# Two token tiles instead of one summed from fetched expert rows, one of them after an fp32 sweep over all experts

## The chip, the core and the metric

The kernel runs on one core of a Trainium2 chip. The metric is the device time of one launch in microseconds, median of the runs. The engines are TensorE (matrix products, results into eight PSUM banks), VectorE, ScalarE, GpSimd and SyncE; in the profile they stand as PE, DVE, ACT, POOL and SP, with PEld for TensorE's loads of weights. Each has its own instruction queue, which it works off in order; they meet through semaphores. SyncE issues nearly all plain DMAs, GpSimd all indirect ones (gathers and scatters by a list of places).

## What is computed

Two transformer-like blocks over 512 tokens of width 1024 in fp32. The change touches only the expert part of the first block. Each token picks, for each of 8 heads, 16 of 16,384 experts, so 128 in all; expert e has a row `u[e]` and a row `v[e]` of 1024 numbers:

```python
q = (xb @ wq).reshape(t, PEER_HEADS, 2, PEER_DQ // 2)
s = jnp.einsum('thpd,hpkd->thpk', q, subkeys).astype(jnp.float32)
s_top, i_top = lax.top_k(s, K)
cand = (s_top[:, :, 0, :, None] + s_top[:, :, 1, None, :]).reshape(t, PEER_HEADS, K * K)
c_top, c_idx = lax.top_k(cand, K)
...
e = i1 * N_KEYS + i2
g = jax.nn.softmax(c_top, axis=-1)
ue = jnp.take(u, e, axis=0)
ve = jnp.take(v, e, axis=0)
act = jax.nn.gelu(jnp.einsum('thkd,td->thk', ue, xb).astype(jnp.float32), approximate=False)
return jnp.einsum('thk,thkd->td', (g * act).astype(xb.dtype), ve)
```

## The kernel before

The 512 tokens are four tiles of 128 (TT = 4). The 16,384 experts are 128 keys of 128 experts each (N_KEYS). The stages in order of time:

- **Scoring** (`scores_*`): queries, then the fp32 scores of all subkeys for all four tiles.
- **The hidden pass** (`hidden_*`): for every key j the 128 rows of u (512 KB, `u_raw`, four buffers) arrive, are split by ScalarE into a float32r part `u_high` and by VectorE into the rest `u_low`, and TensorE forms 3 x 8 products of 128 x 128 with 512 columns, the four tiles' normed tokens `xn`. ScalarE applies the gelu, SyncE stores tiles 1 to 3 to `hidden_scratch` and tile 0 to `units_scratch`. VectorE's splits run two keys ahead of TensorE: split j + 2 waits for the products of key j - 1. So everything is computed for all 16,384 experts, chosen or not.
- **Choice and gates**, in the background of the hidden pass: the generators `choose_*` and `gates_*` are advanced a piece or two at each key (`pace(j)`). VectorE finds the top sixteens tile by tile. For two tiles ("added") GpSimd scatters the gates into `gates_scratch` by 256 indirect DMAs of 128 numbers that add in memory (`add_gates`, L1412), a head of 16 at a time, each head waiting until the tile's previous one has landed. For one tile ("built") the gates are made by TensorE from one-hot matrices. The last tile needs only lists of places.
- **The value pass** (`combine_*`): 64 steps of two keys. The v rows (1 MB a step) and hidden values times gates are split in the same way, and TensorE adds 3 x 2 products of 512 columns for each of three tiles (DENSE = 3) and two halves, 36 a step. The first tile has no products: GpSimd fetches for each of its 128 slots a unit (the hidden value, L1704) and a row of v (L1697) into 8 row buffers, and VectorE adds the row times unit and gate to x (`add_row`, L1824), some 2.17 a step between steps 3 and 61 (`rows_by`).
- The second block (`two_*`) follows, with its own weights.

The order on every engine is the order in which these Python functions write it. VectorE's adds of rows stand between its splits, so a row that has not arrived holds the splits behind it. GpSimd's queue is written by `clear_gates`, `add_gates` and `combine_pool`, one after another.

Of the kernel before, what the change touches and what calls it, by code (L numbers as in the profile page):

```python
# [9 lines left out]
U32 = mybir.dt.uint32  # L10
# [68 lines left out]
class Signals:  # L79


    def __init__(self, nc):
        self.tensor_step, self.scalar_step, self.vector_step, self.pool_step = semaphores(
            nc, "tensor_step scalar_step vector_step pool_step")
# [30 lines left out]
        self.gates_added = semaphores(nc, " ".join(f"gates_added{i}" for i in range(ADDED)))  # L115
# [87 lines left out]
class Machine:  # L203
    def __init__(self, nc, dram):
        self.nc, self.dram = nc, dram
        self.s = s = Signals(nc)
        self.pe = Lane(nc.tensor, s.tensor_step)
# [806 lines left out]
DENSE = TT - 1  # L1014
# [6 lines left out]
ADDED, BUILT = 2, 2  # L1021
TA = ADDED * P
# [8 lines left out]
CLEARED, CLEARINGS = 1024, 32  # L1031
# [11 lines left out]
CHOICE_STEPS = HP // 2 + PEER_HEADS // 2  # L1043

# [3 lines left out]
def pace(j):  # L1048
    return 1 + j % 2 if j < 52 else 2


def tile_of(i):

    return (i + 1) % TT
# [7 lines left out]
class Peer:  # L1062
    def __init__(self, m, keep):
# [5 lines left out]
        self.slot_gate = {i: region.tensor(f"slot_gate{i}", [P, HK], F32) for i in range(ADDED)}  # L1069
        self.slot_place = {i: region.tensor(f"slot_place{i}", [P, HK], U32) for i in range(ADDED)}  # L1070

        self.chosen = [region.tensor(n, [P, P], dtype) for n, dtype in (("key1", F16), ("key2", F16), ("gate", F32))]
        assert region.at <= keep.rows_at + 36864
# [4 lines left out]
        self.u_raw_at = keep.stream_at - U_RAW * KT * P * 4  # L1078
# [27 lines left out]
        hot_end = region.at  # L1106

        at_raw, at_pairs = Region(nc, self.u_raw_at), Region(nc, keep.stream_at)
        self.u_raw = [at_raw.tensor(f"u_raw{i}", [P, KT, P], F32) for i in range(U_RAW)]
        self.u_high = [at_pairs.tensor(f"u_high{i}", [P, KT, P], F32R) for i in range(U_PAIRS)]  # L1110
        self.u_low = [at_pairs.tensor(f"u_low{i}", [P, KT, P], F32R) for i in range(U_PAIRS)]
        self.hidden = [at_pairs.tensor(f"hidden{i}", [P, T], F32) for i in range(OUTS)]
        assert at_pairs.at <= keep.stream_at + WeightStream.BYTES
# [45 lines left out]
def scores_sync(m, keep, p):  # L1159
# [242 lines left out]
def add_gates(m, p):  # L1402
# [1618 lines left out]
```

## Time and profile before

| | us |
|---|---|
| median of 3 runs | 1982.29 |
| range of the runs | 1980.86 to 1982.42 |
| span of the profiled execution | 1979.5 |
| TensorE busy | 1954.4 |
| VectorE busy | 1212.9 |
| GpSimd busy | 875.7 |
| hidden pass, start to end in the profile | 379 to 1094 |
| value pass | 1094 to 1616 |

The profile is one execution; its times count from the first instruction. The span is 2.8 us under the median of the runs, which also holds what lies around it. TensorE's records overlap, since matmuls are pipelined: the cost of one is the distance from start to start, not its duration.

### The profile page before, as it was taken

How to read it: one execution, taken by the hardware profiler on the slowest of the kernel's cores; microseconds unless marked ns; L12 is line 12 of the kernel's file. 1: busy time of each engine (PE TensorE's matmuls, PEld its weight loads, DVE VectorE, ACT ScalarE, POOL GpSimd, SP SyncE). 2: the span in 40 equal slices, each digit the busy share in tenths (PEclk: the TensorE clock that was granted, in tenths of full speed). 3: DMA queues.
4: the chain of work that ended last, by engine and by line, in shares of the span. 5: the costliest groups of instructions: out<-in, count | busy, mean ns of one | idle time of the engine just before them, and what ended most of it. 6: DMA issues, size and time to landing. Idle time of an engine off the chain costs nothing.

```text
span 1979.5 us, 23758 instructions
## 1 busy us (share of the span) xinstructions
PE 1954.4 (99%) x9127; PEld 1586.5 (80%) x9127; DVE 1212.9 (61%) x2188; ACT 728.8 (37%) x1057; POOL 875.7 (44%) x595
## 2 busy tenths in 40 slices
PE   8999999999999999999999999999999999999999
PEld 6777888888888766888888878888888888787787
DVE  3455442499999774222223588888888874795344
ACT  4345432232333344222223333333333334635452
POOL 1000000006878888887700677777787600720000
DMA  7543333146666667866657799999999923332122
GB/s 245 169 136 121 124 111 127 43 142 146 147 147 144 139 118 199 244 146 146 148 183 253 249 373 355 381 373 349 363 375 359 387 75 96 86 88 62 44 95 85
DMA packets 178592, 374.91 MB, mean 189 GB/s; under 512 B 56880, under 2 KB 92208, under 8 KB 169008
## 3 DMA queue, kind: packets, MB, share of 16 engines
q1 hardware_dynamic: 109264, 277.03, 41.0%
q0 software_dynamic: 64000, 84.12, 16.5%
q10 hardware_dynamic: 5216, 12.26, 1.7%
q8 instruction: 72, 1.18, 0.2%
q14 instruction: 40, 0.33, 0.1%
HBM read 312.38 MB, written 60.95 MB: 189 GB/s over the span
## 4 chain that ended last, share of the span: by engine, by line
PE 95%; DVE 3%; ACT 1%; issue 1%; DMA 0%; SPq 0%; DVEq 0%; ACTq 0%
PE bank L1558 35%; PE bank L329 18%; PE bank L331 17%; PE bank L330 17%; PE bank L1438 1%; PE bank L2237 1%; PE bank L1184 1%; PE bank L2217 1%; PE bank L548 1%; PE bank L2226 1%; PE bank L569 0%; DVE mix L919 0%; PE bank L419 0%; DVE v_low L1813 0%; PE bank L604 0%
## 5 line engine op out<-in xcount | busy, mean ns | idle before, releaser
L1412 POOL DMA_INDIRECT gates_scratch<-slot_gate,slot_place x256 | 441.5, 1725 | 299.4 <-DVE slot_place L1379 205.6
L1558 PE MATMUL bank<-xn_low,u_high 128*128 128x512 f32 x1024 | 410.3, 401 | 0.0
L1558 PE MATMUL bank<-xn_high,u_high 128*128 128x512 f32 x1024 | 399.9, 391 | 0.0
L1558 PE MATMUL bank<-xn_high,u_low 128*128 128x512 f32 x1024 | 398.6, 389 | 0.0
L1609 DVE TENSOR_TENSOR u_low<-u_raw,u_high 128x1024 fp32r<-128x1024 f32 x128 | 156.4, 1223 | 265.1 <-ACT u_high L1580 264.7
L329 PE MATMUL bank<-v_high,w_high 128*128 128x512 f32 x768 | 299.3, 390 | 1.4 <-DVE v_low L1813 1.4
L330 PE MATMUL bank<-v_low,w_high 128*128 128x512 f32 x768 | 299.1, 390 | 0.0
L331 PE MATMUL bank<-v_high,w_low 128*128 128x512 f32 x768 | 299.1, 389 | 0.0
L322 DVE TENSOR_TENSOR weights_low<-weights_raw,weights_high 128x1024 fp32r<-128x1024 f32 (+1 forms) x105 | 127.7, 1217 | 228.2 <-ACT weights_high L311 228.2
L1704 POOL DMA_INDIRECT row_unit<-units_scratch,slot_place x128 | 175.1, 1368 | 145.8 <-DMA units_scratch<-hidden 107.1
L1697 POOL DMA_INDIRECT row<-in_peer_v,row_places x128 | 188.7, 1474 | 82.4 <-DVE x L1824 48.9
L1558 PEld LDWEIGHTS bank<-xn_high,u_high 128*128 128x128 f32 x1024 | 192.2, 188 | 40.3
L1558 PEld LDWEIGHTS bank<-xn_low,u_high 128*128 128x128 f32 x1024 | 194.2, 190 | 34.8
L1558 PEld LDWEIGHTS bank<-xn_high,u_low 128*128 128x128 f32 x1024 | 192.3, 188 | 34.7
L1596 ACT ACTIVATE hidden<-bank 128x512 f32<-128x512 f32 x128 | 76.5, 598 | 381.5 <-PE bank L1558 376.9
L1760 ACT ACTIVATE v_high<-v_raw 128x2048 fp32r<-128x2048 f32 x64 | 122.8, 1918 | 207.2 <-PE bank L331 202.7
L311 ACT ACTIVATE weights_high<-weights_raw 128x1024 fp32r<-128x1024 f32 (+1 forms) x105 | 109.2, 1041 | 182.9 <-PE bank L331 177.3
L1813 DVE TENSOR_TENSOR v_low<-v_raw,v_high 128x2048 fp32r<-128x2048 f32 x64 | 146.5, 2289 | 48.1 <-ACT v_high L1760 48.1
L329 PEld LDWEIGHTS bank<-v_high,w_high 128*128 128x128 f32 x768 | 144.2, 188 | 32.4 <-DVE v_low L1813 2.2
L1824 DVE SCALAR_TENSOR_TENSOR x<-row,row_weight,x 128x1024 f32<-128x1024 f32 x128 | 164.2, 1282 | 7.1
L331 PEld LDWEIGHTS bank<-v_high,w_low 128*128 128x128 f32 x768 | 144.2, 188 | 29.9
L330 PEld LDWEIGHTS bank<-v_low,w_high 128*128 128x128 f32 x768 | 144.2, 188 | 29.5
(344 smaller groups left out, 3046.7 us busy)
## 6 DMA issues: line engine op xcount, KB each, us to landing
u_raw<-in_peer_u SPq DMA_DIRECT2D x128, 512.0 KB, 4.1
v_raw<-in_peer_v SPq DMA_DIRECT2D x64, 1024.0 KB, 7.6
weights_raw<-in_w_in SPq DMA_DIRECT2D x62, 512.0 KB, 3.6
hidden_scratch<-hidden SPq DMA_DIRECT2D x128, 192.0 KB
hidden_in<-hidden_scratch SPq DMA_DIRECT2D x32, 768.0 KB, 11.7
gates_scratch<-nothing POOLq DMA_DIRECT2D x32, 512.0 KB, 2.9
gate_in<-gates_scratch SPq DMA_DIRECT2D x32, 512.0 KB, 7.3
weights_raw<-in_w_out SPq DMA_DIRECT2D x16, 512.0 KB, 3.7
```

Source lines behind the costliest of these rows:

```text
L322: dve.engine.tensor_tensor(st.part(st.low[n % st.PAIRS], n), st.part(st.raw[n % st.RAW], n), st.part(st.high[n % st.PAIRS], n).bitcast(F32 ...
L329: engine.matmul(out, lh, rh, start=first, stop=False)
L330: engine.matmul(out, lh, rl, start=False, stop=False)
L331: return engine.matmul(out, ll, rh, start=False, stop=last)
L1412: pool.engine.indirect_dma_start(gates, bass.IndirectOffsetOnAxis(p.slot_place[t][:, i:i + 1], 0), p.slot_gate[t][:, i:i + 1], None, compu ...
L1558: step = pe.engine.matmul(m.bank[b][:, :], left[:, k, :], right[:, k, :], start=(done == 0), stop=(done == 3 * KT - 1))
L1609: dve.engine.tensor_tensor(p.u_low[j % U_PAIRS][:, :, :], p.u_raw[j % U_RAW][:, :, :], p.u_high[j % U_PAIRS][:, :, :].bitcast(F32), ALU.su ...
L1697: pool.engine.indirect_dma_start(p.row[i % ROWS][:, :], None, values, bass.IndirectOffsetOnAxis(p.row_places[:, i:i + 1], 0)).then_inc(s.r ...
L1704: pool.engine.indirect_dma_start(p.unit[:, i:i + 1], None, units, bass.IndirectOffsetOnAxis(p.slot_place[DENSE][:, i:i + 1], 0)).then_inc( ...
L1760: act.engine.activation(p.v_pair[n % 2][0][:, :, :], p.v_raw[n % 2][:, :, :], ACT.Copy).then_inc(s.v_high, 1)
L1813: v.tensor_tensor(low[:, :, :], p.v_raw[n % 2][:, :, :], high[:, :, :].bitcast(F32), ALU.subtract).then_inc(s.v_low, 1)
L1824: v.scalar_tensor_tensor(out=keep.x[:, 0, :], in0=p.row[i % ROWS][:, :], scalar=p.row_weight[:, i:i + 1], in1=keep.x[:, 0, :], op0=ALU.mul ...
```

## The change

Now two of the four tiles are summed from fetched rows (FETCHED = 2), tiles 0 and 1, and only tiles 2 and 3 have products in the value pass: 24 a step instead of 36.

- **A sweep in fp32 for tile 0**, between scoring and hidden pass (`sweep_*`). GpSimd first adds `xn_high` and `xn_low` of tile 0 into `first_xn` (`join_first`). Then 32 times: four keys of u (2 MB, three buffers) arrive, TensorE forms 8 fp32 matmuls of 512 columns (four keys of 128 experts), ScalarE applies the gelu, SyncE stores 256 KB to `first_units_scratch`. Beside it VectorE does three tiles' choice and the top sixteens of the fourth (67 of 73 pieces), ahead of its first u_low.
- **The hidden pass** covers tiles 1 to 3 only: the same 3072 products with 384 columns instead of 512. Its generators of the background advance at half the pace (`pace`).
- **Tile 0's rows during the hidden pass**: `first_rows_pool` fetches the 128 units and rows into three row buffers, after the gate additions; VectorE adds them from key 18 to key 117 (`first_rows_by`), 1.28 a key.
- **One added tile instead of two** (tile 2): 128 scatters, in one chain, and half of the clearing before them. The gates' input of the value pass halves. Tile 3 is built, tile 1's rows are fetched and added in the value pass as tile 0's were before. The choice goes through the tiles in the order 2, 0, 3, 1.

The core of the diff:

```diff
+FETCHED = 2
+DENSE = TT - FETCHED
-COMBINE_BANKS = (4, 5, 6, 7, 0, 1)
+COMBINE_BANKS = (5, 6, 0, 1)
+FIRST_ROWS = 3
+ADDED, FIRST, BUILT, SECOND = 0, 1, 2, 3
+TILES = (2, 0, 3, 1)
-CLEARED, CLEARINGS = 1024, 32
+CLEARED, CLEARINGS = 1024, 16
+CHOSEN_EARLY = 1 + (TT - 1) * CHOICE_PIECES + CHOICE_STEPS
+FIRST_ADD, LAST_ADD = 18, 118
...
+def first_rows_pool(m, p):
...
+    pool.wait_ge(s.gates_placed, 2)
+    pool.wait_ge(s.sweep_summed, SWEEPS)
+    for i in range(2):
+        pool.wait_ge(s.sweep_stored[i], USED + 16 * SWEEPS // 2)
+    for i in range(UNITS):
+        fetch_unit(i)
+    for i in range(HK):
+        if i + UNITS < HK:
+            fetch_unit(i + UNITS)
+        fetch_row(i)
...
+def sweep_tensor(m, keep, p, background):
+    pe, s = m.pe, m.s
+    pe.wait_ge(s.first_joined, 1)
+    for q in range(SWEEPS):
+        b, at = EARLY_BANKS[q % 4], sweep_buffer(q)
+        pe.wait_ge(s.sweep_arrived[at], USED + 16 * KEYS_AT_ONCE * (q // SWEEP_BUFFERS + 1))
+        m.await_bank(b)
+        out = m.bank[b][:, :].rearrange("p (j a) -> p j a", j=KEYS_AT_ONCE)
+        for k in range(KT):
+            step = pe.engine.matmul(out, p.first_xn[:, k, :], p.sweep[at][:, :, k, :], start=k == 0, stop=k == KT - 1)
...
-                step = pe.engine.matmul(m.bank[b][:, :], left[:, k, :], right[:, k, :], start=(done == 0), stop=(done == 3 * KT - 1))
+                step = pe.engine.matmul(m.bank[b][:, 0:TU], left[:, k, :], right[:, k, P:T], start=(done == 0), stop=(done == 3 * KT - 1))
...
+    dve.wait_ge(s.sweep_summed, SWEEPS - 1)
     split(0)
+    dve.wait_ge(s.sweep_summed, SWEEPS)
     split(1)
     yield
+    added = 0
     for j in range(N_KEYS):
         if j + 2 < N_KEYS:
             split(j + 2)
...
+        while added < first_rows_by(j):
+            add_row(added)
+            added += 1
...
         for half, t in HALF_TILES:
-            if t:
+            if t >= FETCHED:
```

On **GpSimd**, the end of the gate additions and what stands behind them, in the program before (each DMA row is one instruction or as many as its x says; `row_...` are row buffers, `row_unit` the units):

```order
L1412 DMA gates_scratch<-slot_gate_100,slot_place_102 4194304x1 [waits gates_added1]
L1412 DMA gates_scratch<-slot_gate_100,slot_place_102 4194304x1 x15
L1697 DMA row_154<-in_peer_v,row_places 128x1024 [waits gates_built,gates_stored,places_ready]
L1697 DMA row_155<-in_peer_v,row_places 128x1024
L1697 DMA row_162<-in_peer_v,row_places 128x1024
L1704 DMA row_unit<-units_scratch,slot_place_171 128x1 [waits hidden_stored0,hidden_stored2,hidden_stored1,u_low,hidden_summed]
L1704 DMA row_unit<-units_scratch,slot_place_171 128x1 x7
L1697 DMA row_174<-in_peer_v,row_places 128x1024
```

The same place on GpSimd in the changed program:

```order
L1463 DMA gates_scratch<-slot_gate_99,slot_place_101 2097152x1 [waits gates_added]
L1463 DMA gates_scratch<-slot_gate_99,slot_place_101 2097152x1 x15
L1476 DMA first_unit<-first_units_scratch,slot_place_102 128x1 [waits x_arrived3,ident_arrived,sweep_summed,gates_placed]
L1476 DMA first_unit<-first_units_scratch,slot_place_102 128x1 x8
L1482 DMA first_row_135<-in_peer_v,first_places 128x1024
L1476 DMA first_unit<-first_units_scratch,slot_place_102 128x1
L1482 DMA first_row_155<-in_peer_v,first_places 128x1024
L1476 DMA first_unit<-first_units_scratch,slot_place_102 128x1
L1482 DMA first_row_156<-in_peer_v,first_places 128x1024
L1476 DMA first_unit<-first_units_scratch,slot_place_102 128x1
L1482 DMA first_row_135<-in_peer_v,first_places 128x1024 [waits rows_added]
```

Behind the last head of additions nothing waited for GpSimd before but the value pass; now the first tile's units and rows stand there, a unit ahead of each row, and the fourth row waits until VectorE has added the first.

On **VectorE**, in the middle of the hidden pass before (u_low is the split of a key's u rows, hot and gate_stage are the one-hot work of the built tile):

```order
L1609 TENSOR_TENSOR u_low_140<-u_raw_135,u_high_137 128x1024 [waits u_high]
L1609 TENSOR_TENSOR u_low_141<-u_raw_136,u_high_138 128x1024 [waits u_high]
L1489 TENSOR_TENSOR hot_1_129<-every_key,key_103 128x2048
L1492 TENSOR_TENSOR hot_130<-every_key,key_104 128x2048 [waits hot_parts]
L1504 SCALAR_TENSOR_TENSOR gate_stage<-bank,gate_stage 128x128x2 [waits gates_moved,vector_step]
```

and at keys 16 to 21 of the hidden pass in the changed program:

```order
L1741 TENSOR_TENSOR u_low_151<-u_raw_142,u_high_148 128x1024 [waits u_high]
L1749 TENSOR_TENSOR first_unit<-first_unit,slot_gate_100 128x8 [waits units_arrived0]
L1753 SCALAR_TENSOR_TENSOR x<-first_row_135,first_unit,x 128x1024 [waits rows_arrived5,row_weighed]
L1741 TENSOR_TENSOR u_low_149<-u_raw_143,u_high_146 128x1024 [waits u_high]
L1753 SCALAR_TENSOR_TENSOR x<-first_row_155,first_unit,x 128x1024 [waits rows_added,rows_arrived6]
L1741 TENSOR_TENSOR u_low_150<-u_raw_144,u_high_147 128x1024 [waits u_high]
L1753 SCALAR_TENSOR_TENSOR x<-first_row_156,first_unit,x 128x1024 [waits rows_added,rows_arrived7]
L1741 TENSOR_TENSOR u_low_151<-u_raw_145,u_high_148 128x1024 [waits u_high]
```

Between the splits, on which TensorE's next keys wait, there are now adds that wait for the landing of a fetched row. The first of them stands behind the split of key 20.

## Rows read from the trace of the kernel before

**Rows 1.** The page, part 1: busy us, share of the span, instructions.

```profile
PE 1954.4 (99%) x9127; PEld 1586.5 (80%) x9127; DVE 1212.9 (61%) x2188; ACT 728.8 (37%) x1057; POOL 875.7 (44%) x595
```

**Rows 2.** Windows by stage: its length, then as the columns' row says.

```profile
core 0: us, PE busy (x) PEld busy (x) DVE busy (x) ACT busy (x) POOL busy (x), PEclk, DMA share, GB/s
345.00:379.00 34.00, 34.00 (x217) 30.58 (x216) 11.18 (x14) 8.21 (x12) 0.00 (x0) 1.00 0.05 16
379.00:1094.00 715.00, 715.00 (x3207) 570.54 (x3207) 420.53 (x1113) 239.12 (x338) 444.80 (x259) 1.00 0.65 162
1094.00:1616.00 522.00, 520.62 (x2296) 430.58 (x2295) 420.14 (x337) 173.86 (x112) 360.50 (x253) 1.00 0.90 344
1616.00:1979.50 363.50, 355.47 (x1830) 289.37 (x1828) 211.42 (x423) 166.55 (x304) 47.57 (x44) 1.00 0.25 76
```

**Rows 3.** Timeline, PE: start us, us, instruction; 256 columns, then 512.

```profile
1629.20 0.28 PE L329 MATMUL bank<-weights_high,h_high 128*128 128x256 f32 x1
1629.32 0.28 PE L330 MATMUL bank<-weights_low,h_high 128*128 128x256 f32 x1
...
1759.56 0.39 PE L329 MATMUL bank<-h_high,weights_high 128*128 128x512 f32 x1
1759.79 0.39 PE L330 MATMUL bank<-h_low,weights_high 128*128 128x512 f32 x1
```

**Rows 4.** Chain that ended last: start us, us, what; fp32, 512 columns.

```profile
1753.68 0.86 PE bank L2247 x2
```

**Rows 5.** Windows, one tile's choice: all engines, then u_low on DVE alone.

```profile
453.75:518.05 64.30, 64.30 (x286) 53.27 (x285) 62.86 (x233) 21.32 (x27) 52.60 (x29) 1.00 0.65 144
...
453.75:518.05 64.30, 14.61 (x13) 1.00 0.65 144
```

**Rows 6.** Timeline, POOL: first additions of heads of 16, two early, two late.

```profile
454.62 1.95 POOL L1412 DMA_INDIRECT gates_scratch<-slot_gate,slot_place  x1 [205.63 <-DVE slot_place L1379]
488.95 1.55 POOL L1412 DMA_INDIRECT gates_scratch<-slot_gate,slot_place  x1 [2.60 <-DMA gates_scratch<-slot_gate,slot_place]
...
926.28 1.55 POOL L1412 DMA_INDIRECT gates_scratch<-slot_gate,slot_place  x1 [1.68 <-DMA gates_scratch<-slot_gate,slot_place]
958.11 1.55 POOL L1412 DMA_INDIRECT gates_scratch<-slot_gate,slot_place  x1 [2.53 <-DMA gates_scratch<-slot_gate,slot_place]
```

**Rows 7.** Windows, POOL alone: additions twice, then unit and row fetches.

```profile
480.00:680.00 200.00, 164.16 (x90) 1.00 0.64 145
830.00:970.00 140.00, 112.57 (x73) 1.00 0.65 145
1101.30:1581.50 480.20, 359.99 (x253) 1.00 0.94 362
```

**Rows 8.** Waits of the value pass: us in total, times, longest us.

```profile
POOL row L1697 <- DVE x L1824: 48.9, 18, 5.7
```

**Rows 9.** Lines L1697, L1704, L1697's first three: ns min/median/max.

```profile
L1697 POOL DMA_INDIRECT row<-in_peer_v,row_places x128: 933/1432/2361, 990.2 to 1580.1; - x128
...
DMA to landing us min/median/max: 4.3/9.6/14.5
...
L1704 POOL DMA_INDIRECT row_unit<-units_scratch,slot_place x128: 940/1032/3030, 1101.3 to 1547.1; - x128
...
L1697 POOL DMA_INDIRECT row<-in_peer_v,row_places x3: 980/1022/1315, 990.2 to 992.8; - x3
...
DMA to landing us min/median/max: 4.9/6.7/6.7
```

**Rows 10.** Windows, 140 us of the value pass.

```profile
1260.00:1400.00 140.00, 140.00 (x619) 115.93 (x619) 114.64 (x84) 47.12 (x27) 103.98 (x74) 1.00 0.95 366
```

**Rows 11.** The page, part 5: xcount | busy us, mean ns | idle before.

```profile
L1609 DVE TENSOR_TENSOR u_low<-u_raw,u_high 128x1024 fp32r<-128x1024 f32 x128 | 156.4, 1223 | 265.1 <-ACT u_high L1580 264.7
L1813 DVE TENSOR_TENSOR v_low<-v_raw,v_high 128x2048 fp32r<-128x2048 f32 x64 | 146.5, 2289 | 48.1 <-ACT v_high L1760 48.1
L1824 DVE SCALAR_TENSOR_TENSOR x<-row,row_weight,x 128x1024 f32<-128x1024 f32 x128 | 164.2, 1282 | 7.1
```

More of the change, by code:

```diff
@@ L1174, in scores_tensor @@
                        [(g % 2) * 4 + i for i in range(4)], lambda i: query_ready(m, 4 * g + i))
-    next(hidden)
     pe.wait_ge(s.subkeys_arrived, 16)
@@ L1219, in scores_vector @@
             v.tensor_copy(p.query[:, 4 * g + i, :], m.bank[(g % 2) * 4 + i][:, :]).then_inc(s.query_dve, 1)
-    next(hidden)
     for t in range(TT):
@@ L1399, in clear_gates, with join_first @@
         pool.engine.dma_start(part, b.nothing[:, :]).then_inc(s.gates_cleared, 16)
+def join_first(m, p):
+    pool, s = m.pool, m.s
+    pool.wait_ge(s.multiplied, m.stream.summed("wq3", 3))
+    high, low = p.xn_high[:, :, 0:P].bitcast(F32), p.xn_low[:, :, 0:P].bitcast(F32)
+    pool.engine.tensor_tensor(p.first_xn[:, :, :], high, low, ALU.add).then_inc(s.first_joined, 1)
 def add_gates(m, p):
@@ new lines, in sweep_scalar @@
+def sweep_scalar(m, keep, p, background, hidden):
+    act, s = m.act, m.s
+    for q in range(SWEEPS):
+        if q == SWEEPS - 1:
+            next(hidden)
+        act.wait_ge(s.sweep_summed, q + 1)
+        if q >= 2:
+            act.wait_ge(s.sweep_stored[q % 2], USED + 16 * (q // 2))
+        act.engine.activation(p.sweep_units[q % 2][:, :, :], m.bank[EARLY_BANKS[q % 4]][:, :].rearrange("p (j a) -> p j a", j=KEYS_AT_ONCE),
+                              ACT.Gelu).then_inc(s.sweep_out, 1)
+        for _ in range(pieces_in_sweep(q)):
+            next(background, None)
@@ L1524, in hidden_sync, with sweep_vector @@
+def sweep_vector(m, keep, p, background, hidden):
+    for _ in range(CHOSEN_EARLY):
+        next(background, None)
+    next(hidden)
 def hidden_sync(m, keep, p, following):
     sp, s = m.sp, m.s
-    def load(j):
-        if j >= U_RAW:
-            sp.wait_ge(s.u_low, j - U_RAW + 1)
-        sp.engine.dma_start(p.u_raw[j % U_RAW][:, :, :], m.dram["peer_u"][j]).then_inc(s.u_arrived[j % U_RAW], 16)
-    sp.wait_ge(s.gates_cleared, 16 * CLEARINGS)
-    for j in range(U_RAW):
-        load(j)
@@ L1660, in combine_sync @@
     yield
-    for t in range(ADDED):
-        sp.wait_ge(s.gates_added[t], 16 * HK)
+    sp.wait_ge(s.gates_added, 16 * HK)
     load_gated(0)
@@ L2901, in tensor_program @@
     mixing_tensor(m, keep, b)
+    scores_tensor(m, keep, b, p)
+    behind = background()
+    sweep_tensor(m, keep, p, behind)
     combining = combine_tensor(m, keep, p)
-    hidden = hidden_tensor(m, keep, p, background(), combining)
-    scores_tensor(m, keep, b, p, hidden)
-    for _ in hidden:
-        pass
+    hidden_tensor(m, keep, p, behind, combining)
     next(combining)
```

255 lines of the change are left out of this document (171 added, 84 removed).

## The prediction

> **What bounds the kernel now.** I read the busy shares of the page first, then the windows by stage with the granted clock, then GpSimd's and TensorE's order of time. TensorE is busy 99% of the span, VectorE 61%, GpSimd 44% [rows 1]. By stage [rows 2]: scoring ends at 379 us; the pass over all experts' u rows (the hidden pass) runs to 1094, 715 us; the value pass (combine) to 1616, 522 us; the second block follows. TensorE is granted 1.00, its 2.4 GHz level, throughout, and in both passes it has practically no idle time. So today only TensorE's instruction count matters. But the value pass also has its DMA engines busy 90% of the time at 344 GB/s, and GpSimd fetches its rows there for 360 us. These are the next bounds, and the change leans on both.
>
> **TensorE's own sum.** A float32r product of 512 columns costs 0.226 us (2304 of them in the 520.6 us of the value pass, [rows 2]; 0.23 from start to start in [rows 3]); one of 256 columns costs 0.12 [rows 3]. By the straight line between them, 384 columns cost 0.173. The hidden pass keeps its 3072 products but goes from 512 to 384 columns: 3072 x 0.053 = 163 us less, so 552 instead of 715 (that still holds the gate matmuls and the 21 us beyond 3072 x 0.226). The value pass drops a third of 2304 products: 768 x 0.226 = 174 us less, so 347. New is the fp32 sweep of 32 x 8 = 256 matmuls of 512 columns. An fp32 matmul of that shape stands as two records that take 0.86 together [rows 4], so 220 us. It is never hidden, since the hidden pass stands behind it on TensorE. Balance: 220 - 163 - 174 = -117 us. If only TensorE counted, the hidden pass would end at 379 + 220 + 552 = 1151 and the value pass at 1498.
>
> **The sweep.** 67.1 MB of u in 220 us is 305 GB/s, plus 8.4 MB of units stored: 343 GB/s, under the 366 at a 0.95 share in [rows 10]. Each load has two sweeps' time (13.8 us) to land. GpSimd's sum of xn_high and xn_low runs beside the scoring matmuls, where GpSimd is idle [rows 2]. VectorE's choice of experts moves into the sweep: a tile takes 64.3 us, of which 14.6 are u_low, so 50 [rows 5]; three and three quarters tiles end near 380 + 188 = 568, before 599, so it costs nothing. Bounds of the sweep: 220 to 240.
>
> **The row chain on GpSimd, where the gain goes.** The first tile's rows are new work in the hidden pass, and all of them wait in one queue behind the gate additions. (1) The places of the added tile are ready 50 us after the scores, at 430. (2) 128 additions instead of 256, but in a single chain: 16 of them and the wait for their landing take 34.3 us with VectorE busy (454.62 to 488.95) and 31.8 with it idle (926.28 to 958.11) [rows 6]; over long stretches it is 2.22 us each (90 in 200 us) and 1.92 (73 in 140) [rows 7]. Some 63 go by 568, the other 65 at about 2.05 us: the end is near 701, bounds 687 (all at 31.8) and 715 (all at 2.22). (3) Nine unit fetches stand before the first row. In the value pass 253 fetches took 480.2 us less 48.9 of waiting for VectorE: 1.7 us each [rows 7, 8]. So 15 us, and the row lands 6.7 us after its issue, as the three did at the median that were fetched under light DMA load [rows 9]: 723, bounds 700 to 745.
>
> VectorE asks for row 0 at key 18. Its queue then holds the u_low splits of key 21 on, and TensorE waits for those. At 4.15 us a key (24 x 0.173) TensorE has done keys 0 to 20 at 599 + 87 = 686. Row 0 at 723, one add (1.28) and one split (1.22, [rows 11]) release it at 726: **a new stall of 40 us** (15 to 60). After that 107 keys: TensorE needs 444 + 21 = 465. GpSimd needs for 1.28 rows a key, each with one unit fetch, 1.28 x 3.4 = 4.36 us a key. Two engines of almost one rate that hold only three row buffers between them lose some: I allow 2%, 9 us. VectorE's 1.22 + 1.28 x 1.28 + some 0.6 of gate work a key fits. The hidden pass ends at 726 + 465 + 9 = 1200, against 1094: **+106 us** (bounds +60 to +190).
>
> Here the Trainium skill speaks against the change: SBUF — State Buffer, section "SBUF: two separate sides", says that GpSimd writes DMA descriptors through a port pair that VectorE holds exclusively in certain operations, so GpSimd's DMAs wait for VectorE. The trace agrees: 34.3 against 31.8 us for 16 additions, and fetches of 0.94 us at best with medians of 1.03 and 1.43 [rows 6, 9]. Without this lock (0.94 + 0.3 per fetch) the rows would never hold TensorE after the stall, and the pass would end some 10 to 20 us earlier; the sum above goes by the loaded rows.
>
> **The value pass.** TensorE's 347 us are out of reach. GpSimd still has 125 rows and 128 units to fetch from the moment the hidden pass is over: it began 7 us after, and the 253 fetches take 431 without waits. With 10 us for the last landing [rows 9] and two more steps (11) that is 459. DMA: a step moves 1.05 MB of values, 2.17 rows of 0.52 and 0.52 of hidden values and gates, 2.71 MB (2.97 before). At 366 GB/s over a 0.95 share [rows 10] the limit is 385, so 7.0 us in 59 steps plus 5 at 5.4: 442. VectorE: 2.29 + 2.17 x 1.28 [rows 11] + an estimated 1.3 for gating and low parts (half of 2048 elements a group at the u_low rate) = 6.4 a step, 405 over the 64, and 1 us more a step of waiting for ScalarE: 465. Three floors at 442 to 465; I take 460 (bounds 420, with fetches at their medians and VectorE free of waits, and 490, if they do not overlap well). **-62 us** against 522. DMA: Bandwidth & Descriptors, section "Where 436 GB/s comes from", of the Trainium skill says that between HBM and SBUF about 358 GB/s bind; the trace has 366 over 140 us, so the measurement decides, but by the page the value pass would last 475.
>
> **Sum.** The profiled execution: 1979.5 + 106 - 62 = 2023.5. The median of the runs is 2.8 above the span, so 2026.
>
> **Rivals.** *A, the row chain is no bound (faster).* If GpSimd is quick now that VectorE is less loaded, and the three floors of the last stage are loose, the stall shrinks to 15 and the value pass takes 425: (1152 + 15) + 425 = 1592 against 1616, 24 less, and with no stall at all 39 less: 1943 to 1958. For it: fetches at their medians, 1.03 and 1.43 us, with 0.3 between, take 1.53 and not 1.7 us each, and VectorE is less loaded in the later additions. Against: the first rows cannot start before 687 even at the best rate seen. It decides if row 0 lands before 690. *B, three buffers are too few (slower).* With eight buffers under full DMA load a row took 9.6 us at the median to land [rows 9]. Three buffers then turn once in 9.6 + 1.3 for the add + 1.7 for a unit fetch, 12.6 us, 4.2 a row, 538 us for 128 rows against 435: +100, 2126; half of it at 8 us landing, 2075. For it: the hidden pass moves 1.4 MB a key, 337 GB/s, nearly the rate of the value pass. Against: at most three rows queue, not eight. *C, both half* (hidden pass ends at 1175, value pass 440): 1982, no change. *D, the sweep drags* (TensorE's clock falls to its other level under fp32, or loads come late). Up to 35 us of it would only take the place of the stall, since the row chain does not hang on TensorE; the case is inside the forecast's range.
>
> **Chances.** Forecast 2026 (own range 1985 to 2065) 0.60, A 0.17, B 0.17, C 0.06. 8 in 10 need 1960 to 2105. A change under 0.2%, 4 us, could not be told from none: faster 0.18, same 0.05, slower 0.77.
>
> **What would show it.** TensorE: the fp32 sweep 218 to 225 us in 512 records at a granted 1.00; one idle stretch of 20 to 60 us near key 21, released by u_low, before it a row add waiting for a row's landing; 4.2 to 4.5 us a key after it. GpSimd: additions end 687 to 715, then fetches without pause to about 1150. Hidden pass over at 1180 to 1220, value pass 440 to 480 with TensorE under 80% busy in it. Wrong if the value pass falls under 425, if row 0 lands by 690, or if rows arrive slower than one in 3.8 us.

## The result: 3.4% slower, and the profile after

The changed kernel takes **2049.44 us** (median of 4 runs, 2044.61 to 2054.40) against 1982.3 for the kernel before on the same chip: a ratio of 1.0342, 95% interval 1.0322 to 1.0362. The forecast was 2026. The profiled execution has a span of 2053.1 us against 1979.5, so 73.6 us are to be explained, and the forecast for this execution was 2023.5.

The busy shares of the page answer to [rows 1]: TensorE went from 99% to 92%, and VectorE and GpSimd do more. Below it stand rows of the page's slices, 51.3 us each.

```profile
PE 1884.6 (92%) x8871; PEld 1527.0 (74%) x8871; DVE 1333.9 (65%) x2330; ACT 723.0 (35%) x1089; POOL 935.7 (46%) x708
...
PE   8999999999999329999999998888888889999999
...
PEclk9999999999999769999999999999999999999999
...
DMA  6521231799987439999999998999999962232122
```

There are two places in which TensorE is short of work: slices 13 and 14 (counted from 0), where it stands, and the value pass, from slice 24, where it is 80 to 90% busy for nine slices. The windows by stage, with the same columns as [rows 2], put numbers to both:

```profile
379.00:599.00 220.00, 220.00 (x519) 97.68 (x517) 186.47 (x862) 31.41 (x47) 109.27 (x65) 1.00 1.01 330
599.00:689.00 90.00, 87.72 (x505) 87.21 (x503) 42.43 (x47) 34.62 (x47) 72.21 (x41) 1.00 0.72 172
689.00:755.00 66.00, 0.00 (x0) 0.00 (x0) 2.31 (x3) 0.00 (x0) 50.23 (x38) 0.51 0.21 16
755.00:1199.00 444.00, 437.52 (x2489) 415.99 (x2490) 326.78 (x332) 167.33 (x259) 314.24 (x245) 0.99 0.95 329
1199.00:1236.00 37.00, 36.94 (x209) 36.62 (x209) 18.85 (x16) 15.69 (x18) 0.00 (x0) 1.00 0.85 316
1236.00:1689.00 453.00, 384.21 (x1537) 304.70 (x1536) 387.96 (x338) 160.45 (x113) 325.38 (x253) 0.93 0.95 362
1689.00:2053.00 364.00, 355.32 (x1822) 289.41 (x1820) 210.47 (x421) 165.93 (x302) 47.66 (x44) 0.99 0.25 76
```

Read as a balance: the hidden pass, with the sweep ahead of it, now ends at 1236 and not at 1094 (+142); the value pass takes 453 and not 522 (-69); the rest is as it was (+0.5). The sum is 73.5.

The sweep is exactly the 220 us of the forecast, in 512 records (first to last start 379.1 to 598.8), at a granted 1.00. The costliest groups of the page, with the columns of [rows 11], show what the two later stages wait for:

```profile
L1690 PE MATMUL bank<-xn_high,u_high 128*128 128x384 f32 x1024 | 348.0, 340 | 74.2 <-DVE u_low L1741 74.1
...
L332 PE MATMUL bank<-v_high,w_high 128*128 128x512 f32 x512 | 214.8, 420 | 68.8 <-DVE v_low L1962 60.9
...
L1753 DVE SCALAR_TENSOR_TENSOR x<-first_row,first_unit,x 128x1024 f32<-128x1024 f32 x128 | 164.5, 1285 | 106.4 <-DMA first_row<-in_peer_v,first_places 87.0
L1637 PE MATMUL bank<-u_sweep,first_xn 128*128 128x512 f32 x512 | 220.1, 592 | 0.0
L1482 POOL DMA_INDIRECT first_row<-in_peer_v,first_places x128 | 167.7, 1310 | 92.8 <-DVE x L1753 62.1
```

**The stall.** The timelines of four engines tell it in order of time (start us, us, instruction, and in brackets the idle time before it and what ended it). First VectorE and ScalarE, where the choice of the added tile's experts ends:

```profile
429.64 0.29 DVE L1358 TENSOR_REDUCE gate_total<-picked 128x8 f32<-128x128 f32 x1 [11.71 <-ACT picked L1300]
```

```profile
427.39 0.60 ACT L1652 ACTIVATE sweep_units<-bank 128x512 f32<-128x512 f32 x1 [6.27 <-PE bank L1637]
428.00 1.28 ACT L1300 ACT_TABLE_LOAD   x1
429.30 0.31 ACT L1300 ACTIVATE picked<-picked 128x128 f32<-128x128 f32 x1
```

Then GpSimd: its first addition, the start of the second head of 16 with its wait for the landing of the first, one addition of unusual length, the last one, the first unit and the first row:

```profile
443.46 1.68 POOL L1463 DMA_INDIRECT gates_scratch<-slot_gate,slot_place  x1 [76.03 <-DVE slot_place L1416]
...
471.57 1.55 POOL L1463 DMA_INDIRECT gates_scratch<-slot_gate,slot_place  x1 [0.30 <-issue]
479.56 1.55 POOL L1463 DMA_INDIRECT gates_scratch<-slot_gate,slot_place  x1 [6.44 <-DMA gates_scratch<-slot_gate,slot_place]
...
492.54 5.51 POOL L1463 DMA_INDIRECT gates_scratch<-slot_gate,slot_place  x1 [0.30 <-issue]
...
735.05 1.55 POOL L1463 DMA_INDIRECT gates_scratch<-slot_gate,slot_place  x1 [0.30 <-issue]
736.90 1.03 POOL L1476 DMA_INDIRECT first_unit<-first_units_scratch,slot_place  x1 [0.31 <-issue]
...
748.27 0.95 POOL L1482 DMA_INDIRECT first_row<-in_peer_v,first_places  x1 [0.30 <-issue]
```

Then VectorE again, which has stood for 71 us when the first units land, and TensorE:

```profile
748.22 0.17 DVE L1749 TENSOR_TENSOR first_unit<-first_unit,slot_gate 128x8 f32<-128x8 f32 x1 [71.25 <-DMA first_unit<-first_units_scratch,slot_place]
752.86 1.28 DVE L1753 SCALAR_TENSOR_TENSOR x<-first_row,first_unit,x 128x1024 f32<-128x1024 f32 x1 [4.47 <-DMA first_row<-in_peer_v,first_places]
754.06 1.22 DVE L1741 TENSOR_TENSOR u_low<-u_raw,u_high 128x1024 fp32r<-128x1024 f32 x1
```

```profile
755.33 0.69 PE L1690 MATMUL bank<-xn_high,u_high 128*128 128x384 f32 x1 [68.62 <-DVE u_low L1741]
755.82 0.52 PE L1690 MATMUL bank<-xn_low,u_high 128*128 128x384 f32 x1
...
758.38 0.52 PE L1690 MATMUL bank<-xn_high,u_high 128*128 128x384 f32 x1
758.70 0.38 PE L1690 MATMUL bank<-xn_low,u_high 128*128 128x384 f32 x1
...
759.26 0.34 PE L1690 MATMUL bank<-xn_low,u_high 128*128 128x384 f32 x1
759.44 0.34 PE L1690 MATMUL bank<-xn_high,u_low 128*128 128x384 f32 x1
```

TensorE ran out of work at 755.33 - 68.62 = 686.7 and stood for 68.6 us; the two levels of its clock can be seen on the far side. From there the rows are added at one in 3.5 us until 1199, and TensorE loses only 5.5 us more to u_low (74.1 in 3 waits, the long one included).

**The value pass.** Its waits (us in total, times, longest; [rows 8] shows one of them before) name many releasers and none that rules:

```profile
ACT w_high L1915 <- DVE hidden_in L1952: 154.6, 26, 10.5
...
PE bank L332 <- DVE v_low L1962: 60.5, 24, 5.1
ACT v_high L1909 <- DMA v_raw<-in_peer_v: 59.5, 33, 4.0
...
ACT v_high L1909 <- PE bank L334: 30.3, 15, 4.1
...
POOL row L1846 <- DVE x L1973: 21.0, 13, 4.4
```

GpSimd waits little for buffers now (21 us; 48.9 before), VectorE has 388 busy us in 453, the DMA share is 0.95, and TensorE waits 60 us besides losing time to a mean granted clock of 0.93. What holds the stage could not be read from this; the experiments took it apart.

### The profile page after: what moved, and what is told of

Read it like the earlier page. It is cut to its first block, busy times and chain, and to the rows that moved or that the text cites. A ratio compares the mean times of both kernels' runs of the same rounds, so it can differ in the third digit from the quotient of the medians.

```text
span 2053.1 us, 23883 instructions
## 1 busy us (share of the span) xinstructions
PE 1884.6 (92%) x8871; PEld 1527.0 (74%) x8871; DVE 1333.9 (65%) x2330; ACT 723.0 (35%) x1089; POOL 935.7 (46%) x708
## 4 chain that ended last, share of the span: by engine, by line
PE 54%; DMA 12%; DVE 11%; POOL 11%; issue 8%; ACT 3%; SPq 0%; DVEq 0%; ACTq 0%; POOLq 0%
PE bank L1690 17%; POOL gates_scratch L1463 10%; PE bank L332 10%; PE bank L334 9%; PE bank L333 9%; DVE x L1973 5%; DMA hidden_in<-hidden_scratch 5%; DMA first_row<-in_peer_v,first_places 3%; PE bank L1637 2%; DMA gates_scratch<-slot_gate,slot_place 2%; DVE v_low L1962 2%; DMA v_raw<-in_peer_v 1%; DVE x L1753 1%; ACT w_high L1915 1%; PE bank L2388 1%
## 5 line engine op out<-in xcount | busy, mean ns | idle before, releaser
L1690 PE MATMUL bank<-xn_high,u_high 128*128 128x384 f32 x1024 | 348.0, 340 | 74.2 <-DVE u_low L1741 74.1
L1690 PE MATMUL bank<-xn_low,u_high 128*128 128x384 f32 x1024 | 358.1, 350 | 0.4 <-issue 0.4
L1690 PE MATMUL bank<-xn_high,u_low 128*128 128x384 f32 x1024 | 346.7, 339 | 0.3 <-issue 0.3
L1463 POOL DMA_INDIRECT gates_scratch<-slot_gate,slot_place x128 | 217.6, 1700 | 151.6 <-DVE slot_place L1416 76.0
L1753 DVE SCALAR_TENSOR_TENSOR x<-first_row,first_unit,x 128x1024 f32<-128x1024 f32 x128 | 164.5, 1285 | 106.4 <-DMA first_row<-in_peer_v,first_places 87.0
L1637 PE MATMUL bank<-u_sweep,first_xn 128*128 128x512 f32 x512 | 220.1, 592 | 0.0
L1482 POOL DMA_INDIRECT first_row<-in_peer_v,first_places x128 | 167.7, 1310 | 92.8 <-DVE x L1753 62.1
L1637 PEld LDWEIGHTS bank<-u_sweep,first_xn 128*128 128x128 f32 x512 | 97.1, 190 | 121.5 <-issue 121.5
L1476 POOL DMA_INDIRECT first_unit<-first_units_scratch,slot_place x128 | 156.7, 1225 | 39.0 <-issue 39.0
L1973 DVE SCALAR_TENSOR_TENSOR x<-row,row_unit,x 128x1024 f32<-128x1024 f32 x128 | 164.6, 1286 | 7.1
```

Of the source, the lines that this page charges most:

```text
L1463: pool.engine.indirect_dma_start(gates, bass.IndirectOffsetOnAxis(p.slot_place[ADDED][:, i:i + 1], 0), p.slot_gate[ADDED][:, i:i + 1], Non ...
L1476: pool.engine.indirect_dma_start(p.first_unit[:, i:i + 1], None, units, bass.IndirectOffsetOnAxis(p.slot_place[FIRST][:, i:i + 1], 0)).the ...
L1482: pool.engine.indirect_dma_start(p.first_row[i % FIRST_ROWS][:, :], None, values, bass.IndirectOffsetOnAxis(p.first_places[:, i:i + 1], 0) ...
L1637: step = pe.engine.matmul(out, p.first_xn[:, k, :], p.sweep[at][:, :, k, :], start=k == 0, stop=k == KT - 1)
L1690: step = pe.engine.matmul(m.bank[b][:, 0:TU], left[:, k, :], right[:, k, P:T], start=(done == 0), stop=(done == 3 * KT - 1))
L1753: v.scalar_tensor_tensor(out=keep.x[:, 0, :], in0=p.first_row[i % FIRST_ROWS][:, :], scalar=p.first_unit[:, i:i + 1], in1=keep.x[:, 0, :], ...
```

## The experiments

The first theory, called theory 1 in the expectations, is that the row chain of GpSimd (additions, then units and rows) sets the end of the hidden pass, not the stall as such, and that the value pass stands on floors close together. Each run is compared with the kernel before; "after" is 2049.4 us, hidden pass to 1236, value pass 453. The value pass is measured from the first to the last start of its products, rounded.

**1. The same rows, asked for later.** VectorE asks for its first row at key 35, not 18. The row is almost there by then: VectorE waits 5.4 us for it.

```diff
-FIRST_ADD, LAST_ADD = 18, 118
+FIRST_ADD, LAST_ADD = 35, 118
```

> VectorE asks for the first tile's row 0 at key 35 instead of key 18, all 128 still by key 117. Theory 1 (the row chain on GpSimd sets the end of the hidden pass: additions until 737, first row at 753, 128 rows at about 3.5 us each until 1199): TensorE's idle 68.6 us near key 21 go, but the keys from 35 on now need 1.54 rows each, 5.4 us a key, so the hidden pass still ends at 1225 to 1240 and the time stays within 10 us of the changed kernel's 2049. Theory 2 (the stall itself is the loss, and the rows would keep up behind it): about 65 us less, 1980 to 1990.

Measured: 2039.4 us (2037.38 to 2042.84), ratio 1.0295 [1.0277, 1.0312]. The stall is gone. Over the whole hidden pass TensorE waits for u_low like this (the waits, on TensorE, 599 to 1222):

```profile
PE bank L1690 <- DVE u_low L1741: 37.6, 28, 3.3
```

The windows of the same run show where the time stayed:

```profile
599.00:757.00 158.00, 158.00 (x914) 152.09 (x913) 77.83 (x87) 60.40 (x89) 123.92 (x75) 1.00 0.71 167
757.00:1222.00 465.00, 421.58 (x2289) 393.81 (x2288) 314.66 (x310) 156.83 (x235) 307.01 (x248) 0.96 0.92 318
```

A wait of 68.6 us was taken away and 10 came back. TensorE works through to 757 and is then slowed for 465 us by short waits and a granted clock of 0.96, because the rows (first add 759.5, last 1186.3) still come at the pace of GpSimd's queue. So the stall is only the form in which the late row chain shows. The theory that the stall itself was the loss (1980 to 1990 us) fell. Theory 1 held to within 3 us: it had the pass end at 1225 at the earliest, and 1222 was measured.

**2. No gate additions ahead.** The 128 scatters and the wait for them are left out.

```diff
-    for head in range(PEER_HEADS):
+    for head in range(0):
...
-    sp.wait_ge(s.gates_added, 16 * HK)
```

> The 128 gate additions ahead of the first tile's rows are left out (the added tile's gates are then zero). Theory 1: the first unit is fetched when the sweep is over, at 600, row 0 lands near 620, before key 18 (about 674), no stall. From there TensorE and the rows have about the same rate, so the hidden pass ends at 1155 to 1180 instead of 1236, and the time is 1970 to 1995. Theory 2' (the rows' own rate, DMA or VectorE, holds the pass at 4.5 us a key and more, wherever it begins): end not before 1195, time over 2008.

Measured: 1976.7 us (1972.18 to 1985.17), ratio 0.9980 [0.9968, 0.9991]. The first row is issued at 619.5, the rows are added from 677.0 to 1119.9, and TensorE waits 2.2 us in all for u_low. The windows, hidden pass after the sweep, then value pass:

```profile
599.00:1156.00 557.00, 554.18 (x3201) 531.87 (x3200) 392.89 (x397) 217.15 (x324) 338.13 (x259) 1.00 0.90 313
1156.00:1609.00 453.00, 381.62 (x1536) 303.49 (x1535) 388.62 (x338) 160.46 (x114) 325.25 (x253) 0.93 0.94 362
```

The hidden pass comes within 5 us of TensorE's own sum (1151), with all rows and units fetched beside it. The rows come at the same pace as in the changed kernel, one in 3.5 us, but from 677 on and not from 753. So it is the 128 additions ahead of them in one queue that cost 80 us. The value pass, untouched, is 453 again.

**3. Half of the additions between the fetches.** 64 go ahead, 64 are dealt out one to every second row; VectorE adds from key 8 on. Nothing is left out.

```diff
-FIRST_ADD, LAST_ADD = 18, 118
+FIRST_ADD, LAST_ADD = 8, 122
...
+ADDS_AHEAD = 64
...
+    given = ADDS_AHEAD
     for i in range(HK):
         if i + UNITS < HK:
             fetch_unit(i + UNITS)
         fetch_row(i)
+        while given < ADDS_AHEAD + (HK - ADDS_AHEAD) * (i + 1) // HK:
+            add_gate(m, p, given)
+            given += 1
```

> 64 additions go ahead as before, the other 64 between the row fetches, one behind every second row; VectorE adds rows from key 8 to key 121. Theory 1: additions ahead end near 590, row 0 lands near 622; a row with its unit and half an addition costs GpSimd 3.13 + 1.0 us and some waiting, 4.1 to 4.3, so the last row comes at 1150 to 1170 and the hidden pass ends at 1170 to 1195: 40 to 65 us less than the changed kernel, 1985 to 2009. If instead the order on GpSimd did not matter, no gain.

Measured: 2006.5 us (1995.30 to 2012.56), ratio 1.012 [1.008, 1.016]: 43 us better than the change, and still 1.2% slower than before. The rows are added from 638.1 to 1164.1, the hidden pass ends at 1185. The same 384 GpSimd instructions still have to go through one queue between 445 and 1152, at 1.84 us each. The better order only lets TensorE work beside them from the start.

**4. A fourth row buffer, paid for with a u buffer.** SBUF, the on-chip memory, has no room for both.

```diff
-FIRST_ROWS = 3
+FIRST_ROWS = 4
...
-U_RAW, U_PAIRS, OUTS = 4, 3, 3
+U_RAW, U_PAIRS, OUTS = 3, 3, 3
```

> Four row buffers for the first tile instead of three; the space comes from one of the four u_raw buffers. If the three buffers hold the rows back (87 us of VectorE waiting for a row, 62 us of GpSimd waiting for a buffer), the rate goes from 3.49 to about 3.2 us a row, which then is faster than TensorE's 4.15 us a key, and 15 to 30 us go: 2020 to 2035. If DMA traffic (a 0.95 share) is what makes a row late, the time stays within 8 us of 2049; if the missing u buffer shows, it is longer.

Measured: 2072.6 us (2065.64 to 2079.22), ratio 1.0471 [1.0448, 1.0495]. VectorE's waits for landing rows fell from 87.0 us to 14.7, but a wait of ScalarE for u rows grew (waits, 750 to 1247):

```profile
ACT u_high L1712 <- DMA u_raw<-in_peer_u: 242.1, 86, 7.8
```

In the changed kernel this row was 49.0 us in 24. The run shows that the u buffer was worth more than the row buffer; what a fourth row buffer alone would bring was not measured.

**5. Nothing of tile 0 in the hidden pass.** Its units and rows are neither fetched nor added there, so its sum is left out.

```diff
-    for i in range(UNITS):
-        fetch_unit(i)
-    for i in range(HK):
-        if i + UNITS < HK:
-            fetch_unit(i + UNITS)
-        fetch_row(i)
```

> The first tile's units and rows are neither fetched nor added in the hidden pass (its sum is left out); sweep, gate additions and value pass stay. This leaves TensorE's own sum: sweep until 599, hidden pass 552, so its end at 1151 (1146 to 1160), the value pass 453 as before, the kernel at 1960 to 1975. If something else than the row chain holds the hidden pass (DMA traffic, the gate work of VectorE), its end is later than 1165.

Measured: 1968.1 us (1967.32 to 1969.14), ratio 0.9931 [0.9908, 0.9953]. The windows:

```profile
379.00:599.00 220.00, 220.00 (x520) 97.74 (x518) 186.53 (x862) 31.41 (x47) 107.50 (x66) 1.00 1.00 330
599.00:1149.00 550.00, 550.00 (x3203) 529.39 (x3202) 238.23 (x253) 215.77 (x324) 113.32 (x66) 1.00 0.64 195
```

This is TensorE's own sum: 220 + 550, hidden pass over at 1149 where the forecast had 1151. And it tells the second half of the story: with the row chain cut out of the hidden pass altogether, the kernel is only 0.7% faster than before. The rest of what TensorE saved is lost in the value pass.

**6 to 12. The value pass taken apart.** Three things were cut there, alone and together. VectorE's additions and the fetched rows were cut to 64 of 1024 numbers (the short rows come from another place; in the run of short rows alone the first eight stay whole), the units' fetches left out:

```diff
-        v.scalar_tensor_tensor(out=keep.x[:, 1, :], in0=p.row[i % ROWS][:, :], scalar=p.unit[:, i:i + 1], in1=keep.x[:, 1, :],
+        v.scalar_tensor_tensor(out=keep.x[:, 1, 0:64], in0=p.row[i % ROWS][:, 0:64], scalar=p.unit[:, i:i + 1], in1=keep.x[:, 1, 0:64],
```

```diff
-        pool.engine.indirect_dma_start(p.row[i % ROWS][:, :], None, values,
+        pool.engine.indirect_dma_start(p.row[i % ROWS][:, 0:64], None, few,
```

```diff
-            pool.engine.indirect_dma_start(p.unit[:, i:i + 1], None, units,
-                                           bass.IndirectOffsetOnAxis(p.slot_place[SECOND][:, i:i + 1], 0)).then_inc(s.units_arrived[n % 2], 16)
...
-            v.tensor_tensor(p.unit[:, part], p.unit[:, part], p.slot_gate[SECOND][:, part], ALU.mult).then_inc(s.row_weighed, 1)
+            v.tensor_tensor(p.unit[:, part], p.slot_gate[SECOND][:, part], p.slot_gate[SECOND][:, part], ALU.mult).then_inc(s.row_weighed, 1)
```

The last run leaves out rows, units and additions of the second fetched tile alike. Its cut of the fetches, shortened, and of the additions:

```diff
-    for i in range(3):
-        fetch_row(i)
...
-    fetch_units(0)
-    for i in range(3, HK):
...
-        fetch_row(i)
...
-        while added < rows_by(n):
-            add_row(added)
-            added += 1
+        if n == 0:
+            v.tensor_copy(p.unit[:, 0:1], p.slot_gate[SECOND][:, 0:1]).then_inc(s.rows_added, HK)
```

Short additions:

> In the value pass VectorE adds only 64 of a row's 1024 columns (the second tile's sum is left incomplete); all fetches stay. That takes about 1.1 us of each of 128 adds from VectorE, 140 us. In the changed kernel the value pass takes 453 us (1236 to 1689), DMA share 0.95 to 0.98. If DMA is the floor it stays at 440 to 453 and the kernel at 2036 to 2049. If VectorE's row adds are the floor, it falls to 400 or less, 1996 or less.

Short rows:

> In the value pass all but the first 8 fetched rows are 64 numbers long (from a wrong place, so the second tile's sum is wrong); VectorE's adds and GpSimd's number of fetches stay. 1.1 MB of the 2.7 MB of a step go. If DMA is the floor, the pass falls to what VectorE or GpSimd set, 253 fetches at 1.5 to 1.7 us and 6.4 us of VectorE a step: 390 to 425 instead of 453, the kernel at 1986 to 2021. If VectorE or GpSimd already are the floor, it stays at 445 to 453.

Both short:

> Both: rows of 64 numbers fetched, 64 columns added. What is left are TensorE's 347 us and GpSimd's 253 fetches. If GpSimd's fetches are a floor of their own, the pass takes 390 to 420 us; if not, 350 to 365 (kernel 1945 to 1961).

No units:

> Left out: the 128 fetches of the second fetched tile's units in the value pass (its rows are weighed by the gates alone); rows and additions stay whole. The two numbers on record differ on what a GpSimd queue half as long can bring. Theory 1 (bytes and VectorE's work hold the stage at 453 us with whole rows, and GpSimd's queue of 253 fetches at 1.65 us is the next floor under them at about 440, which is where the three short runs stopped): only up to 14 us go, 2033 to 2050 us. Theory 2 (GpSimd's queue is the floor of all of them): the stage falls towards TensorE's own 347 us, 1950 to 2010 us.

No units and short additions, so that the bytes stay alone:

> Left out: the second fetched tile's unit fetches, and all but 64 of the 1024 numbers of each of its additions; its rows come whole, so only the bytes of the value pass stand where they stood (GpSimd 125 fetches, VectorE 265 us busy). Without the units alone the stage took 441 us at a DMA share of 0.96. If the bytes hold that stage: it stays at 435 to 445 us, 2025 to 2037 us in all. If VectorE's work held it (384 us busy in 440): it falls to 361 to 390 us, 1950 to 1980 us. In between, 1990 to 2015, both do.

No units, short additions and short rows:

> The short rows and short additions of the run before, and the 128 unit fetches of the value pass left out as well, so that neither bytes nor VectorE nor GpSimd (125 fetches, 206 us) stand in the way. Theory 1 (three floors close together: with two of them cut, GpSimd's queue held the stage at 439 us): the stage falls to TensorE's own 347 to 365 us, 1940 to 1965 us. Theory 2 (a chain of latencies, a gate load to VectorE to ScalarE to VectorE to TensorE with two buffers, holds it at about 440 us whatever the floors are): 2015 to 2035 us.

No fetch and no addition:

> Left out: every fetch and every addition for the second fetched tile in the value pass, so that GpSimd issues nothing there. Theory 1: as the short rows without units, TensorE's own sum with at most some waits for weights, 1935 to 1965 us, TensorE's granted clock back at 1.00 in the stage. Theory 2 (latency chain): 2015 to 2035 us. If this one is over 10 us faster than the short rows without units, the 125 GpSimd descriptors still cost VectorE or the queues something.

Measured (an x marks what stands whole in the value pass; DMA share, VectorE and GpSimd busy us are those of the stage's window):

| run | GpSimd's units | row bytes | VectorE's additions | us | ratio | value pass | DMA share | VectorE | GpSimd |
|---|---|---|---|---|---|---|---|---|---|
| after | x | x | x | 2049.4 | 1.0342 | 453 | 0.95 | 388 | 325 |
| short additions | x | x | | 2035.1 | 1.0271 | 443 | 0.96 | 265 | 332 |
| short rows | x | | x | 2032.0 | 1.0255 | 440 | 0.67 | 386 | 327 |
| both short | x | | | 2030.5 | 1.0248 | 439 | 0.66 | 263 | 334 |
| no units | | x | x | 2033.9 | 1.0266 | 441 | 0.96 | 384 | 224 |
| bytes alone | | x | | 2008.9 | 1.0136 | 417 | 0.99 | 264 | 175 |
| short, no units | | | | 1951.4 | 0.985 | 361 | 0.79 | 263 | 195 |
| no fetch, no addition | | | | 1951.4 | 0.985 | 357 | 0.75 | 230 | 0 |

The intervals of these ratios reach at most 0.0046 to either side. Short additions, short rows and both short had been expected to bring far more if bytes or VectorE held the stage; for both short, 390 to 420 us of value pass were expected if GpSimd's fetches were a floor of their own, and it took 439. The reason stands in its chain of waits over the value pass, which GpSimd now rules (shares of the stretch by line):

```profile
by line: POOL row_unit L1853 36.8%; POOL row L1846 31.6%; issue 16.6%; DMA row<-in_peer_v,row_places 2.4%; DVE v_low L1962 2.1%; PE bank L332 2.0%; PE bank L333 1.9%; PE bank L334 1.9%; DMA row_unit<-units_scratch,slot_place 1.8%; DMA units
```

In the changed kernel the chain over this stretch is a mixture:

```profile
by line: DVE x L1973 21.5%; DMA hidden_in<-hidden_scratch 21.4%; issue 20.8%; DVE v_low L1962 9.1%; DMA v_raw<-in_peer_v 4.0%; ACT w_high L1915 3.6%; DVE hidden_in L1951 2.5%; DVE hidden_in L1952 2.2%; ACT v_high L1909 2.2%; PE bank L332 2.
```

So GpSimd's queue of 253 fetches is a floor of 439 us with bytes and additions cut. Not all of it is GpSimd's own: at 0.94 us and 0.30 between them the fetches would take 314, but they are busy for 334 us and not for 238, and the 96 us between are time in which they wait for VectorE's splits (shown in the next section). With the units gone and all else whole, the bytes and VectorE together hold the stage at 441; the bytes with their units gone and the additions short hold it at 417. Of the runs made, only those with all three cut fall to TensorE's own time, 361, where TensorE is busy 355 us at a granted 1.00. The windows of bytes alone, over the value pass and over 300 us inside it, and then that of short without units:

```profile
1229.00:1646.00 417.00, 369.31 (x1540) 296.06 (x1539) 263.82 (x338) 161.31 (x114) 174.54 (x125) 0.96 0.99 393
1300.00:1600.00 300.00, 262.25 (x1091) 209.59 (x1090) 186.70 (x227) 112.38 (x69) 136.10 (x98) 0.97 1.02 414
```

```profile
1229.00:1590.00 361.00, 354.86 (x1538) 286.68 (x1536) 263.04 (x350) 158.63 (x117) 195.15 (x125) 1.00 0.79 283
```

The run that is short and without units also rules out the theory that a chain of latencies (load, VectorE, ScalarE, VectorE, TensorE over two buffers) holds the stage: the loads of values and gates and their splits were all in it. The step from 361 to 357 is no gain: both runs take 1951.4 us. VectorE whole with bytes and units cut was not run, so a floor of VectorE's own stays open.

No variant that computes the whole result beats the kernel before. A sum from the stages tells what would be needed: with the hidden pass at 1149 and the value pass at 361 the span would be 1149 + 361 + 364 = 1874, plus a few us between them. Each half was reached alone and only by leaving work out, never both in one run.

## Why the prediction was right, and where it was off

**TensorE's own sum (-117): held, with one small miss.** Sweep 220 us (forecast 220), hidden pass 550 (552), end at 1149 (1151), shown by run 5. The value pass on TensorE alone is 361 and not 347: counting 1536 products at 0.226 leaves out 14 us that the stage keeps even at a granted 1.00. Some 6 of them are idle time, the other 8 lie in the products, 0.231 us each there (354.9 us for 1538 records); why is not shown.

**The sweep: held.** A DMA share of 1.01 at 330 GB/s did not slow it. Its records of 592 ns, none over 595, rule out rival D, a sweep that drags.

**The stall: the mechanism and its place held, its size did not.** TensorE ran dry at 686.7 (forecast 686), on the u_low behind the first row's addition. The step that failed is the term for the end of the additions: "the end is near 701", measured 736.9. It has two parts. The places were ready 13 us late, "at 430" against 443.5: VectorE waited 11.7 us for one exp of ScalarE, which stood behind the gelu of a sweep step. The forecast took the length of the choice without asking in which row of ScalarE's order its one exp would stand. And the 128 additions took 293.4 us (443.5 to 736.9), 36.7 a head, above the 34.3 of the upper bound. The first 64 took 2.41 us each, the next 40 2.25, the last 24 2.04. Of the 293.4 us, 237 are 128 additions at their shortest pace of 1.85, 19 are additions that took longer, and 37 are idle time between them. Most of this idle time is waits for landing: up to 7.2 us in the sweep, 22.0 for four heads, where the three in [rows 6] were 1.7 to 2.6. A DMA share of 1.01 stands beside them, but no run changed that share alone, so its part is not shown. What came after was quicker than forecast: nine units in 11.4 us (15), the row landed 4.6 after its issue (6.7). So the stall was 68.6 us instead of 40, outside its range of 15 to 60.

The Trainium skill (SBUF — State Buffer, section "SBUF: two separate sides") has GpSimd's descriptors wait while VectorE holds the shared port pair. The trace agrees. The last 24 additions, beside a VectorE that stands still, took 1546 to 1552 ns each. The addition of 5.51 us shown above ends at 498.05, 1.42 us after this instruction of VectorE:

```profile
492.21 4.42 DVE L1370 TENSOR_TENSOR match<-digit_value,ranks 128x4096 f16<-128x4096 f16 x1
```

In the value pass the same wait is over a quarter of what the fetches cost. Two fetches of the both-short run, each with the split of VectorE that it waits for (two timelines in one):

```profile
1335.47 2.29 DVE L1962 TENSOR_TENSOR v_low<-v_raw,v_high 128x2048 fp32r<-128x2048 f32 x1 [2.00 <-issue]
1336.15 2.43 POOL L1853 DMA_INDIRECT row_unit<-units_scratch,slot_place  x1 [0.30 <-issue]
...
1340.91 2.29 DVE L1962 TENSOR_TENSOR v_low<-v_raw,v_high 128x2048 fp32r<-128x2048 f32 x1 [2.56 <-ACT v_high L1909]
1341.38 2.63 POOL L1853 DMA_INDIRECT row_unit<-units_scratch,slot_place  x1 [0.30 <-issue]
```

Both fetches end 0.8 us after the split. So do all 63 of the run's 253 fetches that took over 1.0 us; 59 of them wait for a v_low. In the changed kernel it is all 133 of 253, 58 behind a v_low, 62 behind the addition of a row and 13 behind another TENSOR_TENSOR; over 0.94 us each that is 88 of 325 us. Short additions therefore did not make the queue faster: 73 fetches are held and not 133, but the 58 behind a v_low for 86 us and not 58, and GpSimd is busy for 332 us and not 325. With the units gone the cut shows alone: 121 of 125 fetches are held in the run of no units, and 37 in that of bytes alone, which has short additions.

**The chain after the stall: held.** 480 us (755.3 to 1235.7) for 107 keys, 4.49 each, against 474, 4.43 each. So the hidden pass missed by 35.7 us: 29.3 at the restart and 6.4 after it. Run 1 corrects the reading, though. The forecast writes the cost as stall plus chain, as if less stall were time won; without any stall the kernel gained 10 us. The end is set by when GpSimd can begin with the rows, and by their rate.

**The value pass: total right, parts uneven.** 453 against 460. Two floors were measured, and both lie lower than forecast: GpSimd's is 439 (459), that of the bytes at most 417 (442). VectorE's 465 is none, since the stage with all its work took 440; what its own would be is open. Its sum does not come out as written either: 128 adds at 1.28 and 3.6 us of other work in 64 steps make 394 us, not 405, and 388 were measured. The bytes were over-priced by the rate: 385 GB/s was called the limit, and the bytes-alone run moved 414 over 300 us. The whole comes out 10 to 14 us above each pair and above GpSimd alone. That this is loss from nearly equal rates with few buffers is argued, not shown. The forecast had no term for it, and that floors set too high made up for it was luck.

The Trainium skill (DMA: Bandwidth & Descriptors, section "Where 436 GB/s comes from") lets about 358 GB/s bind between HBM and SBUF. Here it did not: 382 GB/s were moved in 1300 to 1600 of the changed kernel, and 414 in the bytes-alone run; the measurement decides. The Trainium skill (Perfetto Trace Analysis, section "Roofline") says that one core alone can pull more than 358, up to some 435. With that the trace agrees.

**The rivals.** A, that row 0 lands before 690, fell: it was added at 752.9. B, three buffers too few: VectorE waited 87.0 us in 45 waits for landings, but it takes a row every 3.5 us, not 4.2, so the term was small; run 4 couldn't part it from the u buffer. C, both half, fell with the hidden pass at 1236. The total lay 23.4 us over the forecast and inside the range; by stages, the hidden pass was 36 us over and the value pass 7 under.

## What to carry to other kernels

Work taken from a bound engine is won only as far as every stage's next bounds let it: here TensorE alone could have saved 161 us in the value pass (522 to 361) and 69 came, since a queue of 253 small fetches (439), the bytes (417) and the bytes with VectorE's additions (441) all stood above it. Cut one and the next is there; TensorE was free only where all three were cut. Where new work goes behind other work in an in-order queue, price the queue from its first instruction to its last. Where a queue's instructions vary in length, look at what the other engines end just before the long ones end. And take away the most visible wait in an experiment before calling it the cost.

## What the runs showed of the hardware

- An fp32 product of 512 columns stands as two records of 592 ns, and the pair takes 0.86 us. 256 of them ran at a granted 1.00 for 220 us with no wait.
- After 66 us of standing still (granted 0.51 in the window) the first products of 384 columns start every 0.32 us, from 755.8 to 758.7, and every 0.17 from then on: the levels of 1.2 and 2.4 GHz. In itself that costs under 2 us. Many short waits cost more: in the value pass the granted clock is 0.93 and the products are busy for 384 us, against 355 at 1.00.
- GpSimd issues an indirect fetch every 1.25 us at best (0.94 and 0.30 between, 737 to 753, with VectorE all but idle) and a scattering addition every 1.85. Cutting a fetched row from 1024 to 64 numbers left that price as it was: 1347 ns in the mean whole, 1290 in the run of short rows. The instruction costs, not the bytes.
- A fetch that is written while VectorE runs a split or the addition of a row ends 0.8 us after that instruction: all 133 fetches over 1.0 us in the value pass of the changed kernel, 88 us over 0.94 each. A scattering addition ended 1.42 us after a VectorE instruction of 4.42 us, and took 5.51.
- One core moved 414 GB/s over 300 us with the DMA engines at a share of 1.02.
